# Recurrent core: score products between the two steps of a level, solves in two steps, score masks split over engines

### Which function is being tuned?

```python
def step(state, inp):
    r_t, w_t, k_t, v_t, kk_t, a_t = inp
    sa = jnp.einsum('bhvk,bhk->bhv', state, kk_t)
    state = (state * w_t[:, :, None, :]
             - sa[..., :, None] * (kk_t * a_t)[..., None, :]
             + v_t[..., :, None] * k_t[..., None, :])
    return state, jnp.einsum('bhvk,bhk->bhv', state, r_t)
...
_, out = lax.scan(step, state0, tuple(seq_first))
```

### What does the change do?

The order of TensorE's work in a level becomes x step, products, t step, and `l_products` of the next chunk stand between the last x and t step. ScalarE copies the first bank of scores, whole, and GpSimd multiplies columns 128 to 511 by a mask in SBUF; VectorE copies the second bank through its mask, ahead of the additions of that level. The block that links the two halves now comes from two small transposed matmuls in the products. The first solve step also multiplies it with the second half's inverse (`linked`), and the crossing step and its copies are gone: two solve steps instead of three. The values are made and copied tile by tile.

```diff
@@ core_pool
                     did(pool, pool.tensor_scalar(s_ended(i), s_scaled(i), small(PEND + 8 * i + c), None, ALU.mult),
-                        "state_scaled")
+                        "scaled_or_masked")
+                for i in range(3):
+                    pool.wait_ge(E("scores_out"), 3 * c + i + 1)
+                    held = w(CA[i])[:, P:512]
+                    did(pool, pool.tensor_tensor(held, held, tri[:, :], ALU.mult), "scaled_or_masked")
@@ core_act
+            def scores_out(c, i):
+                act.wait_ge(E("products_done"), 3 * c + i + 1)
+                did(act, act.activation(w(CA[i])[:, 0:512], score_bank(0), ACT.Copy), "scores_out")
...
                 for n in range(1, 5):
                     for i in range(3):
                         x_kept(c, n, i)
-                act.wait_ge(E("mv_done"), c + 1)
-                did(act, act.activation(W[:, CD[0]:CD[2] + 1, 0:P], bank(6)[:, 0:384].rearrange("p (i n) -> p i n", i=3),
-                                        ACT.Copy), "mv_kept")
+                    if n < 4:
+                        scores_out(c, n - 1)
                 for i in range(3):
-                    act.wait_ge(E("solve_done"), 9 * c + 0 + i + 1)
+                    act.wait_ge(E("mv_done"), 3 * c + i + 1)
+                    did(act, act.activation(w(CD[i])[:, 0:P], bank_b(i)[:, 192:320], ACT.Copy), "mv_kept")
+                for i in range(3):
+                    act.wait_ge(E("solve_done"), 6 * c + i + 1)
                     did(act, act.activation(wv(i)[half(0)], bank_a(i)[half(0), 0:256], ACT.Copy), "solve_kept")
+                    did(act, act.activation(linked(i), bank_b(i)[half(0), 0:P], ACT.Copy), "solve_kept")
                 for i in range(3):
-                    act.wait_ge(E("solve_done"), 9 * c + 3 + i + 1)
-                    did(act, act.activation(wv(i)[half(1)], bank_b(i)[half(1), 0:256], ACT.Copy), "solve_kept")
-                for i in range(3):
-                    act.wait_ge(E("solve_done"), 9 * c + 6 + i + 1)
+                    act.wait_ge(E("solve_done"), 6 * c + 3 + i + 1)
                     did(act, act.activation(zu(i), bank_a(i)[:, 0:256], ACT.Copy), "solve_kept")
@@ core_dve
             def scores_copy(c, i):
                 dve.wait_ge(E("products_done"), 3 * c + i + 1)
-                for h in range(2):
-                    V_(dve.copy_predicated(w(CA[i])[:, h * 512 + 64:h * 512 + 512], keep[:, 64:512],
-                                           score_bank(h)[:, 64:512]), "scores_kept")
+                V_(dve.copy_predicated(w(CA[i])[:, 512:1024], keep[:, 0:512], score_bank(1)), "scores_kept")
...
                 add(c, 0)
-                add(c, 1)
-                scores_copy(c, 0)
-                add(c, 2)
-                scores_copy(c, 1)
-                add(c, 3)
-                scores_copy(c, 2)
+                for n in range(1, 4):
+                    scores_copy(c, n - 1)
+                    add(c, n)
                 add(c, 4)
@@ core_pe
             def products(c, i):
...
+                for h in range(2):
+                    ins = mm(score_bank(h)[half(1), 0:64], w(Z + i)[half(h), tok(c, 1)], w(B + i)[half(h), tok(c, 0)])
                 ins.then_inc(E("products_done"), 1)
...
             def solves(c):
                 for i in range(3):
-                    pe.wait_ge(E("inverse_ready"), 18 * c + 15 + i + 1)
+                    pe.wait_ge(E("inverse_ready"), 21 * c + 18 + i + 1)
+                    pe.wait_ge(E("mv_kept"), 3 * c + i + 1)
                     for h in range(2):
...
+                        ins = mm(bank_b(i)[half(0), h * 64:h * 64 + 64], below(i, h), inv(c, i, h, 1, half(1)))
                     ins.then_inc(E("solve_done"), 1)
                 for i in range(3):
-                    pe.wait_ge(E("solve_kept"), 9 * c + 0 + i + 1)
+                    pe.wait_ge(E("solve_kept"), 9 * c + 2 * i + 2)
                     for h in range(2):
-                        ins = mm(bank_b(i)[half(1), h * P:h * P + P], crossing(i, h), wv(i)[half(0), h * P:h * P + P])
-                    ins.then_inc(E("solve_done"), 1)
-                for i in range(3):
-                    pe.wait_ge(E("solve_kept"), 9 * c + 3 + i + 1)
-                    for h in range(2):
-                        ins = mm(bank_a(i)[half(1), h * P:h * P + P], inv(c, i, h, 1, half(1)),
-                                 wv(i)[half(1), h * P:h * P + P], False, True)
+                        ins = mm(bank_a(i)[half(1), h * P:h * P + P], linked(i)[:, h * 64:h * 64 + 64],
+                                 wv(i)[half(0), h * P:h * P + P], False, True)
                     ins.then_inc(E("solve_done"), 1)
@@ the loop of core_pe
                 transposes(c, 2)
-                level_x(c, 1)
-                level_t_step(c, 1)
-                products(c, 0)
-                level_x(c, 2)
-                level_t_step(c, 2)
-                products(c, 1)
-                level_x(c, 3)
-                level_t_step(c, 3)
-                products(c, 2)
+                for n in range(1, 4):
+                    level_x(c, n)
+                    products(c, n - 1)
+                    level_t_step(c, n)
                 level_x(c, 4)
+                if c < NC - 1:
+                    l_products(c + 1)
                 level_t_step(c, 4)
                 values(c)
-                if c < NC - 1:
-                    l_products(c + 1)
                 solves(c)
                 ends(c)
```

More of the change, by code:

```diff
@@ L105, in shape_constants @@
     put("ret_chunk", np.stack([np.exp(64 * lg[2 * i + tcol // 64]) for i in range(2)], 1))
-    keep = np.concatenate([(r < 64) & (k >= 0), r <= k, r < k, r <= k, m1, m1t, m1t, m1], 1).astype(np.int32)
+    keep = np.concatenate([(r < 64) == (k >= 64), r <= k, r < k, r <= k, m1, m1t, m1t, m1], 1).astype(np.int32)
     half = 32
@@ L144, in build @@
         bs = sb("sgu_bias", [P, 2, P])
+        tri = sb("score_masks", [P, 384])
         keep = sb("keep", [P, 768], I32)
@@ L440, in crossing, with below, linked @@
             return w(CA[i])[half(0), h * 512 + 64:h * 512 + 128]
+        def below(i, h):
+            return w(CA[i])[half(1), h * 512:h * 512 + 64]
+        def linked(i):
+            return xbuf(i)[half(0)]
         def level_t(i, h, n, rows):
@@ L523, in units @@
                     if c > 1:
-                        pool.wait_ge(E("solve_done"), 9 * (c - 2) + 6 + i + 1)
+                        pool.wait_ge(E("solve_done"), 6 * (c - 2) + i + 1)
                     did(pool, pool.tensor_copy(inverse(c, i).rearrange("p (x n) -> p x n", x=4),
@@ L528, in core_pool @@
             units(0)
+            did(pool, pool.tensor_copy(tri[:, :], keep[:, 128:512]), "core_zeroed")
             pool.wait_ge(E("p_end"), 3)
@@ L609, in begin @@
                                      l_turned(i).unsqueeze(2).to_broadcast([P, 2, 5, 64]), level_masks(), ALU.mult),
-                   "levels_ready")
+                   "inverse_ready")
             def add(c, n):
@@ L627, in state_next @@
                     dve.wait_ge(E("chunk_done"), 3 * c + i + 1)
-                    dve.wait_ge(E("state_scaled"), 3 * c + i + 1)
+                    dve.wait_ge(E("scaled_or_masked"), 6 * c + i + 1)
                     V_(dve.scalar_tensor_tensor(state(i), bank_b(i)[:, 192:256], small(PEND + 8 * i + c), s_ended(i),
@@ L664, in l_products @@
                 if c > 0:
-                    pe.wait_ge(E("mv_kept"), c)
+                    pe.wait_ge(E("scores_out"), 3 * c)
+                    pe.wait_ge(E("scores_kept"), 3 * c)
                 def l(i, at, h, q, out, first, second):
@@ L690, in level_x @@
                 for i in range(3):
-                    pe.wait_ge(E("inverse_ready"), 18 * c + 3 * n + i + 1)
+                    pe.wait_ge(E("inverse_ready"), 21 * c + (2 * i + 2 if n == 0 else 3 * n + 3 + i + 1))
                     if n == 0:
-                        pe.wait_ge(E("levels_ready"), 3 * c + i + 1)
                         if c > 0:
@@ L727, in products @@
                 else:
-                    pe.wait_ge(E("scores_kept"), 6 * c + 2 * i)
+                    pe.wait_ge(E("scores_out"), 3 * c + i)
+                    pe.wait_ge(E("scores_kept"), 3 * c + i)
                 for x, s in enumerate((B + i, KK + i)):
                     for h in range(2):
-                        ins = mm(score_bank(h)[:, x * 256:x * 256 + 256], w(s)[half(h), tt], both(Z, i, 21, tt)[half(h)])
+                        mm(score_bank(h)[:, x * 256:x * 256 + 256], w(s)[half(h), tt], both(Z, i, 21, tt)[half(h)])
@@ L732, in products @@
+                for h in range(2):
+                    ins = mm(score_bank(h)[half(1), 0:64], w(Z + i)[half(h), tok(c, 1)], w(B + i)[half(h), tok(c, 0)])
                 ins.then_inc(E("products_done"), 1)
             def values(c):
-                pe.wait_ge(E("scores_kept"), 6 * c + 6)
                 for i in range(3):
```

(17 more changed lines are left out.)

### What did one profiled run look like?

One profiled execution on the slowest core, in us unless ns is written; L12 is line 12 of the kernel. 1 busy time (PEld: TensorE's weight loads), 2 busy tenths in 40 slices (PEclk: granted clock), 3 DMA queues, 4 the chain that ended last, 5 costly groups with the idle time before them and its releaser, 6 DMA issues.

```text
span 2595.0 us, 37066 instructions
## 1 busy us (share of the span) xinstructions
PE 2435.0 (94%) x15044; PEld 1421.0 (55%) x15206; DVE 1426.0 (55%) x1604; ACT 920.8 (35%) x1225; POOL 932.3 (36%) x550
## 2 busy tenths in 40 slices
PE   4989989999899999999998998999789999999997
PEld 1655548885445555555554666575345555555553
DVE  5974666553496630566314874355587640466414
ACT  3255424431154520445213323221155431355314
POOL 0212121110255531555314888001336532455331
PEclk7999999999899999999998999989999999999998
DMA  8611030000301133111312622300121122211322
GB/s 332 238 46 49 14 110 3 4 3 16 122 25 49 60 105 120 62 52 50 123 69 109 114 63 77 122 1 25 49 82 62 53 89 107 90 49 65 121 78 76
DMA packets 55370, 199.98 MB, mean 77 GB/s; under 512 B 5792, under 2 KB 15520, under 8 KB 52256
## 3 DMA queue, kind: packets, MB, share of 16 engines
q1 hardware_dynamic: 47424, 180.05, 20.3%
q10 hardware_dynamic: 7776, 17.56, 1.9%
HBM read 168.22 MB, written 29.36 MB: 76 GB/s over the span
## 4 chain that ended last, share of the span: by engine, by line
PE 79%; DVE 10%; POOL 3%; issue 3%; ACT 3%; DMA 2%; ACTq 0%; DVEq 0%; another core or an unknown queue 0%; POOLq 0%; SPq 0%
PE pt L1290 16%; PE pt L1296 15%; PE pt L1293 15%; PE pt L1875 11%; PE pt L655 7%; PE pt L425 3%; PE pt L855 2%; PE pt L2752 2%; PE pt L2758 2%; PE pt L2755 2%; DMA work<-in_w_mod 1%; PE pt L346 1%; PE pt L411 1%; DVE work L1520 1%; DVE work L3010 1%
## 5 line engine op out<-in xcount | busy, mean ns | idle before, releaser
L1240 POOL TENSOR_TENSOR slots<-work,weights_rounded 128x512 bf16<-128x512 f32 (+2 forms) x239 | 435.7, 1823 | 604.4 <-ACT weights_rounded L1412 317.5
L1293 PE MATMUL pt<-work,weights_rounded 128*128 128x512 bf16 x1208 | 327.2, 385 | 2.2
L1290 PE MATMUL pt<-rounded,weights_rounded 128*128 128x512 f32 x624 | 210.6, 454 | 12.3 <-POOL slots L1240 6.6
L1290 PE MATMUL pt<-rhs_rounded,weights_rounded 128*128 128x512 f32 x624 | 209.0, 451 | 9.0 <-DVE work L972 4.2
L655 PE MATMUL pt<-work 64*64 64x64 f32 (+3 forms) x4572 | 186.5, 244 | 19.6 <-ACT work L545 9.4
L1290 PE MATMUL pt<-hidden_rounded,weights_rounded 128*128 128x512 f32 x704 | 203.5, 424 | 0.3
L1293 PEld LDWEIGHTS pt<-work,weights_rounded 128*128 128x128 bf16 x1248 | 100.1, 99 | 168.8 <-issue 98.0
L655 PEld LDWEIGHTS pt<-work 64*64 64x64 f32 (+2 forms) x4572 | 163.0, 138 | 44.3 <-ACT work L545 13.8
L1296 PE MATMUL pt<-hidden_rounded,slots 128*128 128x512 bf16 x691 | 176.6, 387 | 1.1
L1406 ACT ACTIVATE weights_rounded<-work 128x512 fp32r<-128x512 f32 x196 | 123.9, 632 | 133.5 <-PE pt L1296 125.2
L1296 PE MATMUL pt<-rounded,slots 128*128 128x512 bf16 x607 | 167.9, 389 | 1.4 <-issue 0.2
(11 more groups left out here) (393 smaller groups left out, 4135.5 us busy)
## 6 DMA issues: line engine op xcount, KB each, us to landing
work<-in_w_up SPq DMA_DIRECT2D x64, 512.0 KB, 4.1
work<-in_w_down SPq DMA_DIRECT2D x37, 704.0 KB, 4.0
work<-in_w_mod SPq DMA_DIRECT2D x10, 2048.0 KB, 7.9
slots<-in_w_in SPq DMA_DIRECT2D x31, 512.0 KB, 3.6
slots<-in_w_up SPq DMA_DIRECT2D x24, 512.0 KB, 4.8
x_scratch<-work ACTq DMA_DIRECT2D x16, 512.0 KB, 2.6
work<-x_scratch SPq DMA_DIRECT2D x16, 512.0 KB, 7.7
slots<-in_w_v SPq DMA_DIRECT2D x10, 512.0 KB, 4.2
```

Source lines behind the costliest of these rows:

```text
L1240: did(pool, pool.tensor_tensor(dst, raw, high.bitcast(F32), ALU.subtract), name)
L1290: pe.matmul(out, whi[:, k * P:k * P + P], rhs_hi(k), start=first and k == ks[0], stop=False, skip_group_check=True)
L1293: pe.matmul(out, top_half(whi)[:, k * P:k * P + P], rhs_lo(k), start=False, stop=False, skip_group_check=True)
```

### How fast was the old version?

| | |
|---|---|
| profiled execution: time, span | 2596.78 us, 2595.0 us |
| busy, whole span: PE, DVE, ACT, POOL | 2435.0 (94%), 1426.0 (55%), 920.8 (35%), 932.3 (36%) us |
| chain that ended last, share of L655 | 7% |
| one chunk, 404.70 to 431.20 us: PE busy, PE loads, DVE, ACT, POOL | 24.70, 21.63, 16.06, 10.68, 3.87 us |
| one chunk: granted TensorE clock | 1.00 |

### What was predicted before the run?

It took in-order TensorE, exposed to VectorE's mask copy and additions, as the bound: 2.25 us lost and 1.36 us given back, about 0.8 us per chunk, 6 us for eight, giving 2603 us, range 2594 to 2610.

### Did it help?

Run time stayed within half a per cent, up by 0.28%.

The changed kernel takes 2603.84 us (median), the kernel before 2596.62 us in the same comparison: ratio 1.0028, 95% interval 1.0020 to 1.0036, so 5 to 9 us slower. The prediction was 2603 us.

A forecast was written before the change was run, and what follows sets the result against it.

The forecast's parts named there:

- The step that the products hide ScalarE's copies and no longer the additions: In a level, products between x and t step cover ScalarE's copies, 0.90 us, but no longer VectorE's additions, 1.33 us.
- The step that a level grows by 0.75 us: Recurrent core: the next t step starts at 3.8 us instead of 3.06 us, 0.75 us more for each of two levels.
- the two small matmuls: In the products on TensorE: the added matmuls take 0.1 us beside the products' 1.13 us.
- The step that the mask copy stands ahead of the additions and delays them: VectorE in a level: the one mask copy left, some 0.77 us, ends near 1.0 us, the additions at 2.3 us.
- The sum for a chunk: Per chunk: 2.25 us lost, 1.36 us given back behind the levels, solves included; growth of about 0.8 us.
- the first products: Ahead of a chunk's first t step: they now stand there and start it 0.85 us later.
- the wait for the copied values: Behind the levels: 0.64 us given back, since the copies now stand behind other matmuls.
- The solves: ScalarE's chain of solve copies loses 1.20 us for three smaller copies of about 0.28 us each, 0.36 us net gain.
- The condition for not being slower: TensorE works between additions, mask copy precedes first sum: 0.3 us less per level and in the solves, about 2593 us.

### Why was the prediction right?

**The main cause.** The change puts the score products between the x step and the t step of a level. Before, they stood behind the t step and covered VectorE's additions of 1.33 us while TensorE worked; VectorE's mask copies followed when nobody waited. Now VectorE's mask copy (0.74 us), its three additions (1.33 us) and TensorE's x step of the last tile with the products (1.8 us) run one behind the other: a level takes 3.94 us instead of 3.06 us. With the level order alone undone in the changed kernel it took 2591.12 us (ratio to the kernel before 0.9978, 0.9969 to 0.9988) instead of 2603.84 us (1.0028, 1.0020 to 1.0036). With the level order alone put into the old kernel, whose mask copies are longer (1.35 us), it took 2624.59 us (1.0103, 1.0077 to 1.0130). The order costs this much only together with a mask copy on VectorE: with the new order kept and all score work taken off VectorE, the kernel took 2591.08 us (0.9980, 0.9968 to 0.9991), as little as with the order undone.

**The step that the products hide ScalarE's copies and no longer the additions.** Right. In the changed kernel's trace TensorE's weight loads of the x step stand 0.45, 0.25 and 0.25 us for one addition each, and the wait for ScalarE's x copies, 0.36 us a level before, is gone. A gap of 0.36 us was exchanged for 0.95 us of gaps.

**The step that a level grows by 0.75 us.** Right in mechanism, small by 0.13 us: 0.88 us was measured. The term that was mis-sized is the two small matmuls added to the products, set at 0.1 us. With them it is 1.51 us from the start of the products to VectorE's copy, without them (the old kernel with the level order alone changed) 1.25 us, so they cost 0.26 us on this path.

**The step that the mask copy stands ahead of the additions and delays them.** Right. Without score work on VectorE the additions start at the end of the t step's first tile and a level takes 3.52 us. Of the level's loss of 0.88 us the copy is thus 0.42 us. The other 0.46 us is not all exposed additions: the two small matmuls lengthened a level by 0.15 us in the old order too (3.21 instead of 3.06 us), which leaves some 0.3 us for the additions. No run separates these two in the new order.

**The sum for a chunk: 2.25 us lost up to the last x step, 1.00 us of waits given back behind the levels and 0.36 us in the solves.** The total came out better than its terms. By these terms a chunk grows by 0.89 us, which the prediction rounded to about 0.8 us, and 0.89 us was measured (26.52 to 27.41 us); eight times that is 7.1 us, and the medians differ by 7.2 us. But the last x step ended 2.62 us later in the chunk (12.75 us behind the chunk's first transposes before, 15.37 us after), 0.37 us more than the sum had: each of two levels grew by 0.13 us more than forecast, the way from the last of them to the end of the last x step became 0.1 us longer and not 0.1 us shorter, and the first products put the first t step off by 0.76 us instead of 0.85 us. Between there and the first copy of the solves 1.29 us came back instead of 1.00 us (that copy was 1.33 us later): the wait for the copied values was taken as 0.64 us from the modelled ends of matmuls, and the weight loads show 0.78 us; the rest of this difference is not explained. The solves gave 0.44 us instead of 0.36 us. That these misses cancel is luck. In the changed kernel TensorE's loads run from the last x step of the levels through the next chunk's first matrices, the last t step, the values and the first solve step without a gap, so both waits are gone, as forecast.

**The condition for not being slower: TensorE works on while the next tile is added, and the copy is out of the way before the first sum arrives.** The first half happens: each tile's x step starts within 0.05 us of the end of its own addition. It helps little, since TensorE takes its work in order and the products stand behind the last tile's x step. The second half does not: the additions start 0.03 us behind the copy. Where the copy was out of the way, in the kernel without score work on VectorE, it took 2591.08 us; the prediction had put that case at about 2593 us.

**The copy's place in VectorE's order is not the cause.** Put behind the additions, in the same order of TensorE, the kernel got no faster: 2607.98 us (1.0045, 1.0030 to 1.0059). The additions then start earlier, but the next products wait 0.51 us for the bank that the copy empties.

**A rival in the hardware.** GpSimd's mask (1.00 us from 413.92) runs beside VectorE's additions (1.33 us from 413.95), and these take the same 1.33 us as before the change; with two such masks a level it is again 1.33 us, though only the last addition runs beside them there. The Trainium skill's page "SBUF — State Buffer", section "SBUF: two separate sides", says that VectorE and GpSimd lock a shared port pair for a whole instruction, and that VectorE needs it in a two-port performance mode or, against a GpSimd operation that reads SBUF, with two inputs in SBUF. The additions have one input in PSUM; by that rule they don't wait, and the trace agrees with its 1.33 us.

What stays open: the gains in front of the solves and in them were measured together by undoing the level order, and apart only by the marks in the trace, not by runs of their own. The size of the gain that is left is open too. With the order undone the ratio makes the kernel 5.7 us faster than the one before, but the core in its trace is only 2.8 us shorter (208.4 instead of 211.3 us); with the score work off VectorE it is 5.2 and 2.1 us. The spans outside the core, which no edit touches, lie between 2378 and 2387 us in the profiled executions, so a few microseconds of either gain may come from there.

### What carries over to other kernels?

When an engine takes its work in order, filler work covers only the hand-off that it stands in: put it where the longest chain of other engines runs (here VectorE's 1.33 us of additions, not ScalarE's x copy). Count what the move uncovers, and every reader that must empty the filler's buffer before its next turn, since it joins the loop whichever side of the other work it stands on. A change that bundles a bad order with good steps can show a small loss: here the good steps without the order were 0.2% faster than the kernel before, and the order without the good steps, with the old and longer copies, 1% slower.

### What did the runs show of the hardware that was not expected?

Two extra float32 matmuls of 64x64 by 64 columns, one for each head, at the end of the products put the point at which VectorE could start its copy off by 0.26 us (1.25 to 1.51 us from the start of the products), and in the old order by 0.30 us (2.45 to 2.75 us from the start of the t step), while the same two matmuls lengthened TensorE's whole busy stretch by 0.15 us (2.84 to 2.99 us with the level order undone). What a small matmul costs a waiting engine was here more than what it adds to TensorE's stretch.
